# A weight split moved from VectorE to GpSimd in the transition before attention

**Profile.** The page is one execution under the profiler, slowest core; times in us unless marked ns, Lnnn a source line. Parts: engine busy times, 40 slices in busy tenths (PEclk is TensorE's granted clock), DMA queues, the critical chain, the costliest instruction groups (busy, mean ns, idle before and its releaser), DMA issues.

```text
span 1209.1 us, 17510 instructions
## 1 busy us (share of the span) xinstructions
PE 1171.6 (97%) x6508; PEld 934.6 (77%) x6508; DVE 737.0 (61%) x974; ACT 520.0 (43%) x792; POOL 393.8 (33%) x272
## 2 busy tenths in 40 slices
PE   5789999999999999999999999999999999999998
PEld 2458888788787888888787777677788888888887
DVE  8998687979863553243854777948644444442323
ACT  4466444443443342143423677755434443442311
POOL 4973100366553431000305345402343334420000
PEclk9999999999999999999999999999999999999999
DMA  9887655177633323231223322211222222223221
GB/s 374 339 271 179 260 204 207 45 268 255 249 122 105 104 75 135 103 106 70 83 105 105 105 78 80 88 35 70 105 105 76 97 104 104 91 97 125 92 82 70
DMA packets 34984, 162.25 MB, mean 134 GB/s; under 512 B 12768, under 2 KB 13088, under 8 KB 16688
## 3 DMA queue, kind: packets, MB, share of 16 engines
q1 hardware_dynamic: 25632, 161.15, 37.5%
q10 hardware_dynamic: 9296, 0.34, 0.6%
HBM read 152.79 MB, written 2.13 MB: 128 GB/s over the span
## 4 chain that ended last, share of the span: by engine, by line
PE 83%; DVE 9%; issue 2%; SPq 2%; ACT 2%; POOL 1%; DMA 1%; DVEq 0%; POOLq 0%; ACTq 0%
PE psum L2095 17%; PE psum L2097 17%; PE psum L2096 17%; PE psum L2361 3%; PE psum L2360 3%; PE psum L2362 3%; PE psum L2263 3%; PE psum L2264 3%; PE psum L2265 3%; SPq L333 2%; PE psum L2421 1%; PE psum L2442 1%; PE psum L2409 1%; PE psum L2129 1%; PE psum L2403 1%
## 5 line engine op out<-in xcount | busy, mean ns | idle before, releaser
L2095 PE MATMUL psum<-hhi,whi 128*128 128x512 f32 x896 | 352.0, 393 | 0.9 <-DVE wlo L1426 0.9
L2097 PE MATMUL psum<-hhi,wlo 128*128 128x512 f32 x896 | 348.9, 389 | 0.0
L2096 PE MATMUL psum<-hlo,whi 128*128 128x512 f32 x896 | 348.8, 389 | 0.0
L1426 DVE TENSOR_TENSOR wlo<-raw,whi 128x2048 fp32r<-128x2048 f32 x79 | 187.9, 2378 | 185.0 <-ACT whi L803 185.0
L803 ACT ACTIVATE whi<-raw 128x2048 fp32r<-128x2048 f32 x80 | 153.2, 1914 | 166.9 <-PE psum L2362 74.3
L615 POOL TENSOR_TENSOR ca<-ca,cb 128x512 f32<-128x512 f32 x44 | 137.6, 3126 | 235.7 <-ACT ca L963 235.7
L2095 PEld LDWEIGHTS psum<-hhi,whi 128*128 128x128 f32 x896 | 168.5, 188 | 38.5 <-issue 2.1
L2097 PEld LDWEIGHTS psum<-hhi,wlo 128*128 128x128 f32 x896 | 168.2, 188 | 35.1
L2096 PEld LDWEIGHTS psum<-hlo,whi 128*128 128x128 f32 x896 | 168.3, 188 | 34.1
L1626 DVE SCALAR_TENSOR_TENSOR ca<-psum,convp,ca 128x511 f32<-128x511 f32 x44 | 32.9, 749 | 182.6 <-ACT ca L958 182.6
L965 ACT ACTIVATE ghi<-ca 128x512 f32 (+1 forms) x44 | 27.8, 633 | 149.4 <-POOL ca L615 149.4
(11 more groups left out here) (411 smaller groups left out, 1846.5 us busy)
## 6 DMA issues: line engine op xcount, KB each, us to landing
raw<-in_units SPq DMA_DIRECT2D x92, 1024.0 KB, 4.8
ada_raw<-in_ada_w SPq DMA_DIRECT2D x24, 1024.0 KB, 8.2
ada_ring<-in_ada_w SPq DMA_DIRECT2D x24, 1024.0 KB, 4.8
qk_sw<-ca SPq DMA_DIRECT2D x32, 128.0 KB, 2.3
u<-in_x_blocks SPq DMA_DIRECT2D x1, 2048.0 KB, 9.7
x<-in_x_t SPq DMA_DIRECT2D x1, 2048.0 KB, 8.2
out_rows<-y_late SPq DMA_DIRECT2D x8, 256.0 KB, 2.0
bc_par<-in_s_bc SPq DMA_DIRECT2D x1, 1024.0 KB, 4.9
```

The source lines that it names most:

```text
L1426: TT(wlo[:, s, :], raw[:, s, :], whi[:, s, :].bitcast(F32), ALU.subtract).then_inc(split_lo, 1)
L2095: M(out, w_hi, hi[:, k, :], start=(k == 0), stop=False)
L2096: M(out, w_hi, lo[:, k, :], start=False, stop=False)
L2097: return M(out, w_lo, hi[:, k, :], start=False, stop=(k == KT - 1))
```

**Old kernel.**

- median of 3 runs: 1212.21 us (1211.85 to 1215.84)
- profiled execution: 1210.92 us, span 1209.1 us
- TensorE busy: 1171.6 us, 97% of the span
- VectorE busy: 737.0 us, 61%
- ScalarE busy: 520.0 us, 43%
- GpSimd busy: 393.8 us, 33%
- share of TensorE in the chain that ended last: 83%
- VectorE's share of that chain: 9%
- splits on VectorE (line 1426): 79, 2,378 ns on average; 2.29 us for the one at 545.44
- granted TensorE clock: 0.996 of full

**Reference program.**

```python
x = x + g_c[:, None, :] * rms_norm(h, norm_g[i, 3])          # end of layer 0
...
h = modulate(rms_norm(x, norm_g[i, 0]), sh_t, sc_t)          # start of layer 1
...
q, k, v = jnp.split(h @ w_qkv, 3, axis=-1)
```

**Patch.** The low part of value unit `U_V + 1` is made by GpSimd in the second transition (`r == 1`), behind its two roots and ahead of its additions. VectorE no longer makes it between parts 3 and 4, and waits for GpSimd's signal before its next split.

```diff
                     nc.gpsimd.tensor_tensor(root, nwt[:, 0, 0:QT], power[:], ALU.pow).then_inc(ready, 1)
+                if r == 1:
+                    pool.wait_ge(split_hi, U_V + 2)
+                    nc.gpsimd.tensor_tensor(wlo[:, 1, :], raw[:, 1, :], whi[:, 1, :].bitcast(F32),
+                                            ALU.subtract).then_inc(split_lo, 1)
                 for f in POOL_X[r]:
...
             ffn(0)
-            next_input(1, {3: lambda: split_low(U_V + 1, 1, None)})
+            next_input(1, {})
...
+            dve.wait_ge(split_lo, U_V + 2)
             split_low(U_V + 2, 0, None)
```

**Outcome.** Change in run time: +0.2%.

| | before | after | ratio |
|---|---|---|---|
| median, 20 runs each | 1212.24 us | 1214.69 us (1211.01 to 1219.49) | 1.002, 95% interval 1.0012 to 1.0029 |
| the same, in a later set of runs (23 and 12) | 1213.23 us | 1214.59 us | 1.0014, 95% interval 1.0004 to 1.0024 |

The change makes the kernel slower by 0.1 to 0.3%, some 1.5 to 3.5 us by the first interval.

The account below looks back on a forecast made before the run. The prediction took TensorE to bound this stretch: about 2.8 us of new early waiting less the 1.15 us saved at part 3 gave net 1.65 us longer, 1213.9 us, range 1210.9 to 1216.4.

Parts of the forecast that it names:

- The collision: VectorE's addition for part 1, at 584.02, also with two SBUF operands, is held by GpSimd's split until about 587.0.
- The early wait: TensorE waits about 2.8 us before the low products of part 0, as hlo of part 0 lands at about 589.7.
- The estimate of the hold: On VectorE, the addition for part 1 waits about 3.0 us for GpSimd's split.
- The gain: TensorE's wait of 1.15 us before the low products of part 3 vanishes; the split took 2.94 us on VectorE.
- The sum: Over the transition TensorE waits about 2.8 us early and the later 1.15 us vanish: net 1.65 us longer.
- The way to the other side: VectorE's addition isn't held; TensorE loses 0.45 us at the low products of part 1, saves 1.15 us: about 1211.5 us.

**Why the prediction was right.**

The prediction was 1213.9 us, slower by 1.7; measured were 1214.69 us against 1212.24, slower by 2.45, and in a later set of runs 1214.59 against 1213.23, slower by 1.36. The main cause is the one that it named: while GpSimd makes the split, VectorE's addition for part 1 is held, 3.43 us in place of 0.69, and TensorE stands idle for 2.47 us before the low products of part 0. That is more than the wait of 1.15 us at part 3 that the change takes away.

- **The collision.** The step was read off one row: VectorE's split overlapped a GpSimd addition and took 2.94 us in place of 2.29, so VectorE's addition, which also reads two operands from SBUF, would wait until GpSimd's split ends. It took 3.43 us in place of 0.69, and ended 0.56 us behind the split. With the second operand of this one addition taken from PSUM, and GpSimd's split left where the change put it, the addition took 0.68 us, TensorE's wait of 2.47 us went, and the kernel took 1213.44 us against 1213.51 for the kernel before. With no split on any engine, and both operands in SBUF, it took 0.69 us. Another row of the kernel after says the same: VectorE's scaling of part 0, which reads one 128x512 operand from SBUF and one from PSUM, took 0.76 us in the middle of GpSimd's split. The Trainium skill, "SBUF — State Buffer", under "Who interferes with whom", has the rule: a VectorE instruction with two inputs in SBUF contends with a GpSimd instruction that reads SBUF. The traces here agree, 3.43 against 0.68 us.

- **More rows that it could have rested on.** The trace of the kernel before has six splits of 3.38 us besides the one of 2.94, and all seven began inside a GpSimd instruction on 128x512 values from SBUF; the other 72 took 2.28 or 2.29 us. The hold also goes the other way: a GpSimd product of 128x512 values that began at 361.29 us, 0.37 us behind a VectorE split of 2.28 us, took 3.06 us and ended 1.15 us after the split, where GpSimd's additions of that size take 1.3. Four of the 72 began inside such a GpSimd product too; there GpSimd's row is the long one (5.34 to 5.43 us). Which of the two is held is thus not read off the starts alone.

- **The early wait.** Predicted were about 2.8 us before the low products of part 0. The idle time is 2.47 us, and by the distance from the norm's first product those low products start 2.64 us later than before. The estimate of the hold was 3.0 us, and it was 2.74.

- **The gain.** The wait of 1.15 us at part 3 vanished as predicted. With the split left out on all engines the transition took 1.45 us less than before, and no other wait took its place. So of the 2.94 us that this split took on VectorE, TensorE got back 1.45, which is 0.30 more than the idle time by which the prediction sized the gain.

- **The sum.** Predicted were 1.65 us net, 2.8 less 1.15. From the norm's first product to the low products of part 4, two of three traces of the kernel after show 1.30 and 1.32 us more than the one trace of the kernel before; the third shows 2.88. Two runs in which additional idle products of TensorE filled most of the early wait show 1.30 and 1.37. The difference to 1.65 is the gain: with 1.45 us for it, a loss of 2.75 is left, close to the 2.8 forecast.

- **What was left out.** In one of three traces the granted clock fell behind the wait, to 0.58 over 4 us, and the products there took 0.63 us in place of 0.39. That accounts for the difference of 1.6 us between the traces. The prediction had no such term. How much of it is in the medians isn't settled: the first interval (1.5 to 3.5 us) holds 2.88 us and begins just above 1.30, the second (0.5 to 2.9 us) holds both. That the absolute time came within 0.8 us of the measured one is in part luck, since the kernel before itself had medians of 1212.24, 1213.51 and 1213.23 us in three sets of runs.

- **The way to the other side** said that, were the addition not held, 0.45 us would be lost at part 1 by GpSimd's late additions and about 0.7 us gained overall. The run with the operand in PSUM made just that case: 0.39 us idle there, 0.74 us gained in the transition. The kernel's time has an interval of 1.4 us to either side there, in which this gain can't be told from none.

**What to carry to other kernels.**

Before an elementwise operation goes to GpSimd to relieve VectorE, look at which VectorE instructions will run beside it, and from where they read: here one with two operands in SBUF waited until GpSimd's split was done (3.43 us), one with an operand in PSUM did not (0.68 us). The longer GpSimd's instruction, the more of it can be left to wait for; 2.74 us were lost to one of 4.82. Not every GpSimd instruction costs that: VectorE's addition for part 0 overlapped GpSimd's root over 128x4 values, whose row lasts 1.01 us, and took its usual 0.69.

Price the gain by the wait on the critical engine (1.15 us idle, 1.45 in the stretch), not by the duration of what is moved (2.94 us), and measure a change of one or two microseconds over the stretch where it acts, since single executions of one kernel differ by more (1211.01 to 1219.49 us).

**What the runs showed of the hardware.**

- A held VectorE instruction counts as busy: the row of the addition shows a long instruction (3.43 us for 0.69), with no idle time before it. A busy share doesn't tell such an engine from one that works.
- The same wait of TensorE (2.47, 2.47 and 2.45 us in three traces of the kernel after) was followed by the lower clock once and twice not. Behind the wait of 1.15 us in the kernel before, and of 0.75 us in the kernel with ten more idle products, the clock stayed at 1.00. The Trainium skill, "TensorE: Matmul & The Clock Gate", under "What's actually happening", says that the clock is gated by how busy TensorE has been of late; the trace with 0.58 agrees, and the other two show that a wait of this length alone doesn't decide it.
